# First weight roundings on ScalarE, recurrence constants beside HGRN, sample probabilities turned amid keys

### What does this kernel compute?

```python
def mixer_block(x, conv_buf, h0, pool_buf, s0, pos0, lb, p):
    z = jnp.einsum('btd,de->bte', x, p['w_in']) + p['b_in']
    u, v, yg, xb, c, q, f, i, go, gz = jnp.split(z, SPLIT_POINTS, axis=-1)
    o_a, v_rows = chunk_sgu(u, v, ...)
    xc, conv_new = causal_conv(xb, conv_buf, p['conv_w'], p['conv_b'])
    h, h_new = rg_lru(xc, h0, ..., p['lru_lambda'])
    o_b = jax.nn.gelu(yg) * h
    o_c, pool_new = pool_mixer(c, pool_buf, pos0, ...)
    o_d, s_new = hgrn2(q, f, i, go, s0, lb, p['hgrn_norm_g'])
    proj = jnp.einsum('btgc,gcd->btgd', stack([o_a, o_b, o_c, o_d]), p['w_branch'])
    gates = jax.nn.sigmoid(gz.reshape(B, T, N_BRANCH, D_MODEL))
    return jnp.einsum('btd,de->bte', jnp.sum(gates * proj, axis=2), p['w_out'])

def rg_lru(x, h0, w_r, b_r, w_i, b_i, lam):
    ...
    log_a = -LRU_C * r * jax.nn.softplus(-lam)
    a = jnp.exp(log_a)
    bx = jnp.sqrt(-jnp.expm1(2.0 * log_a)) * (i * xf)

def cross_attend(x, mem_k, mem_v, wq, wo):
    q = (x @ wq).reshape(B, T, X_HEADS, X_HDIM)
    s = jnp.einsum('bthd,bmhd->bhtm', q, mem_k) * (X_HDIM ** -0.5)
    o = jnp.einsum('bhtm,bmhd->bthd', softmax(s), mem_v)
    return o.reshape(B, T, D_MODEL) @ wo
```

### What was edited?

There are three parts. At the start ScalarE rounds the first four weight slices (one per token tile, behind that tile's standard deviation), and GpSimd keeps their subtractions; TensorE does half of a tile's product before it turns the next tile, and VectorE splits a turned tile before it normalises the next one. The RG-LRU constants (`rates`) leave the first convolution and are made in three pieces after the first three HGRN norms, on VectorE and ScalarE; the first convolution goes ahead of the fourth pool window, into a buffer of its own, and GpSimd's bias on `v` goes behind the first sigmoids. In the attention the turning of a sample's probabilities (`PT`), and ScalarE's copy of them, go between the second and third of the four pieces of the next keys (`KT`), and ahead of the wait for the values.

```diff
@@ -137,8 +137,10 @@
...
             low(f"S{item}")
-        if 3 <= item < ITEMS - 1:
-            for n in range(4):
+        for n in range(4):
+            if n == 2 and prompts < item <= ITEMS:
+                high(f"PT{item - 1}")
+            if 3 <= item < ITEMS - 1:
                 high(f"KT{item + 1}_{n}")
...
@@ -148,7 +150,6 @@
...
         elif prompts < item <= ITEMS:
-            high(f"PT{item - 1}")
             low(f"O{item - 1}")
...
@@ -221,6 +222,8 @@
...
         steps.append(step)
+        if step[1] == "norm" and step[2] < KW - 1:
+            steps.append(("lru", "rates", step[2]))
         done += weight.get(step[1], 1)
...
@@ -234,6 +237,8 @@
...
     for j in range(KW):
+        if j == KW - 1:
+            steps.append(("lru", "conv", 0))
         steps.append(("pool", "window", j))
...
@@ -241,7 +246,6 @@
...
             steps.append(("split", 2, j - 1))
-    steps.append(("lru", "conv", 0))
     steps.append(("split", 2, KW - 1))
...
@@ -438,7 +442,7 @@
...
         kdT = place("kdT", 47552, [P, 5, P])
-        conv_out = [tmp[:, 0], place("conv_odd", 47552, [P, T])[:]]
+        conv_out = [place("conv_even", 47552, [P, T])[:], tmp[:, 0]]
         s_pr = place("s_pr", 48192, [P, 4, P])
...
@@ -872,9 +877,15 @@
...
 
+            def first_weights_hi(n):
+                act.wait_ge(z_landed[n], 16)
+                act.activation(z_hi_of(n)[:], z_raw[n][:], ACT.Copy).then_inc(z_hi_first, 1)
+
             for t in range(NT + 1):
...
                     deviation(t, TILES[t])
+                if t < Z_RAW:
+                    first_weights_hi(t)
                 if 1 <= t <= NT:
...
@@ -943,6 +954,12 @@
...
             def lru(what, j):
+                if what == "rates" and j == 0:
+                    act.wait_ge(lr_c0, 1)
+                    act.activation(small[:, 4:8], small[:, 0:4], ACT.Exp, scale=-1.0).then_inc(lr_y, 1)
+                if what == "rates" and j == 1:
+                    act.wait_ge(lr_u, 1)
+                    act.activation(small[:, 0:4], small[:, 8:12], ACT.Ln).then_inc(lr_l, 1)
                 if what == "scan":
...
@@ -950,11 +967,6 @@
...
                     act.wait_ge(st_cols, KW + j)
-                if j == 0:
-                    act.wait_ge(lr_c0, 1)
-                    act.activation(small[:, 4:8], small[:, 0:4], ACT.Exp, scale=-1.0).then_inc(lr_y, 1)
-                    act.wait_ge(lr_u, 1)
-                    act.activation(small[:, 20:24], small[:, 8:12], ACT.Ln).then_inc(lr_l, 1)
                 for name, row, dst in ((f"rp{j}", PAR_BR, 1), (f"ip{j}", PAR_BI, 2)):
...
@@ -1066,9 +1078,9 @@
...
 
-            def keys_turned(item):
+            def keys_turned(item, parts):
                 if item < ITEMS and attention_item(item)[3]:
-                    for n in range(4):
+                    for n in parts:
                         copy_out(f"KT{item}_{n}", kv_t[attention_item(item)[2]][:, 2 * n:2 * n + 2, :], (0, 512))
...
@@ -1085,16 +1097,17 @@
...
 
-            keys_turned(0)
+            keys_turned(0, range(4))
             for item in range(ITEMS + 1):
-                keys_turned(item + 1)
+                keys_turned(item + 1, (0, 1))
+                if item > TP // P:
+                    copy_out(f"PT{item - 1}", pT[(item - 1) % 2][:, 0:2, :], (0, 256))
+                keys_turned(item + 1, (2, 3))
                 if item in (6, 8):
...
                         copy_out(f"PT{item - 1}{'ab'[s]}", pT[(item - 1) % 2][:, 4 * s:4 * s + 4, :], (0, 512))
-                elif item:
-                    copy_out(f"PT{item - 1}", pT[(item - 1) % 2][:, 0:2, :], (0, 256))
                 if item < TP // P:
...
@@ -1289,12 +1302,13 @@
...
             for t in range(NT + 1):
-                if t < NT:
-                    turn_tokens("xT", x_tok, t, ln_out, t + 1)
                 if t:
...
                     z_mm(("z", "i", t - 1, 0))
+                if t < NT:
+                    turn_tokens("xT", x_tok, t, ln_out, t + 1)
+                if t:
                     z_mm(("z", "i", t - 1, 1))
...
@@ -1532,13 +1546,13 @@
...
 
-            def turn_keys(item):
-                if item == ITEMS or not attention_item(item)[3]:
+            def turn_keys(item, parts):
+                if item >= ITEMS or not attention_item(item)[3]:
                     return
...
                 pe.wait_ge(k_landed[kset], 16 * (n // 3 + 1))
-                for n in range(4):
+                for n in parts:
                     ps, fu = acquire(pe, f"KT{item}_{n}")
...
@@ -1574,7 +1588,15 @@
...
                         m.then_inc(fu, 1)
-                    turn_keys(item + 1)
+                turn_keys(item + 1, (0, 1))
+                if TP // P < item <= ITEMS:
+                    it = item - 1
+                    pe.wait_ge(att_prob, it + 1)
+                    ps, fu = acquire(pe, f"PT{it}")
+                    for m2 in range(2):
+                        m = pe.transpose(ps[:, P * m2:P * m2 + P], prob[it % 2][:, 0, P * m2:P * m2 + P], ident)
+                    m.then_inc(fu, 1)
+                turn_keys(item + 1, (2, 3))
                 if item - 2 >= TP // P:
...
@@ -1589,12 +1611,7 @@
...
                     pe.wait_ge(v_landed[kset], 16 * v_use[kset])
-                pe.wait_ge(att_prob, it + 1)
                 if it >= TP // P:
-                    ps, fu = acquire(pe, f"PT{it}")
-                    for m2 in range(2):
-                        m = pe.transpose(ps[:, P * m2:P * m2 + P], prob[it % 2][:, 0, P * m2:P * m2 + P], ident)
-                    m.then_inc(fu, 1)
                     released(f"PT{it}")
...
@@ -1835,9 +1853,10 @@
...
                         dve.wait_ge(ld_first, 32)
-                    norm_apply(t, x_tok[0:TILES[t], t, :], lng, lnb, TILES[t], ln_out)
                 if t:
                     x_rest(t - 1)
+                if t < NT:
+                    norm_apply(t, x_tok[0:TILES[t], t, :], lng, lnb, TILES[t], ln_out)
             for k in range(4):
...
@@ -1997,33 +2016,38 @@
...
 
-            def lru_conv(j):
-                x = conv_out[j % 2]
-                if j == 0:
-                    lam = pc[:, PAR_LAM:PAR_LAM + 4]
-                    link(dve.tensor_scalar(small[:, 28:32], lam, -1.0, None, ALU.mult))
-                    dve.tensor_tensor(small[:, 0:4], small[:, 28:32], lam, ALU.max).then_inc(lr_c0, 1)
-
+            def lru_rates(n):
+                lam, less = pc[:, PAR_LAM:PAR_LAM + 4], small[:, 28:32]
+                ratio, tiny, log1p = small[:, 12:16], small[:, 38:42], small[:, 0:4]
+                if n == 0:
+                    link(dve.tensor_scalar(less, lam, -1.0, None, ALU.mult))
+                    dve.tensor_tensor(small[:, 0:4], less, lam, ALU.max).then_inc(lr_c0, 1)
+                elif n == 1:
                     dve.wait_ge(lr_y, 1)
...
                     dve.wait_ge(lr_u, 1)
-                    link(dve.tensor_scalar(small[:, 12:16], small[:, 8:12], -1.0, None, ALU.add))
-                    link(dve.tensor_scalar(small[:, 16:20], small[:, 12:16], 0.0, None, ALU.is_equal))
-                    link(dve.tensor_tensor(small[:, 12:16], small[:, 12:16], small[:, 16:20], ALU.add))
-                    link(dve.reciprocal(small[:, 12:16], small[:, 12:16]))
+                    link(dve.tensor_scalar(ratio, small[:, 8:12], -1.0, None, ALU.add))
+                    link(dve.tensor_scalar(tiny, ratio, 0.0, None, ALU.is_equal))
+                    link(dve.tensor_tensor(ratio, ratio, tiny, ALU.add))
+                    link(dve.reciprocal(ratio, ratio))
+                else:
                     dve.wait_ge(lr_l, 1)
-                    link(dve.tensor_tensor(small[:, 20:24], small[:, 20:24], small[:, 16:20], ALU.add))
-                    link(dve.tensor_tensor(small[:, 20:24], small[:, 20:24], small[:, 4:8], ALU.mult))
-                    link(dve.tensor_tensor(small[:, 20:24], small[:, 20:24], small[:, 12:16], ALU.mult))
-                    link(dve.scalar_tensor_tensor(small[:, 20:24], small[:, 28:32], 0.0, small[:, 20:24], ALU.max, ALU.add))
-                    dve.tensor_scalar(pc[:, 109:113], small[:, 20:24], -LRU_C, None, ALU.mult)
-                    dve.tensor_scalar(pc[:, 113:117], small[:, 20:24], LRU_C, None, ALU.mult).then_inc(lr_c0, 1)
+                    link(dve.tensor_tensor(log1p, log1p, tiny, ALU.add))
+                    link(dve.tensor_tensor(log1p, log1p, small[:, 4:8], ALU.mult))
+                    link(dve.tensor_tensor(log1p, log1p, ratio, ALU.mult))
+                    link(dve.scalar_tensor_tensor(log1p, less, 0.0, log1p, ALU.max, ALU.add))
+                    dve.tensor_scalar(pc[:, 109:113], log1p, -LRU_C, None, ALU.mult)
+                    dve.tensor_scalar(pc[:, 113:117], log1p, LRU_C, None, ALU.mult).then_inc(lr_c0, 1)
+
+            def lru_conv(j):
+                x = conv_out[j % 2]
                 xs = xpad[:, j, 3 + TP:].rearrange("p (b t) -> p b t", b=NSEQ)
...
                 dve.wait_ge(zeroed, 4)
```

(21 more changed lines are left out.)

### What did one profiled run look like?

How to read it: one execution, slowest core, us unless ns; L and a number is a source line. 1 busy time by engine, 2 the same in 40 slices (tenths; PEclk the granted TensorE clock), 3 DMA queues, 4 the chain that set the end, 5 groups by cost and what they waited for, 6 DMA issues and landing times.

```text
span 1388.0 us, 21409 instructions
## 1 busy us (share of the span) xinstructions
PE 1277.8 (92%) x8589; PEld 1167.7 (84%) x8589; DVE 789.7 (57%) x1051; ACT 567.6 (41%) x795; POOL 628.9 (45%) x829
## 2 busy tenths in 40 slices
PE   4999999999999799999999999888975999999985
PEld 4998989999989699999999889766964888888862
DVE  7237163462638777674221540333567799888856
ACT  1354522526331344251110011453044788888853
POOL 8598778876347556664565535110001000000052
PEclk9999999999999899999999999998976999999997
DMA  7553324332122222333437102466165899999972
GB/s 254 160 213 116 107 86 122 114 94 84 48 76 70 69 85 76 87 107 99 137 91 241 39 1 92 181 255 238 46 234 180 316 412 410 411 411 412 410 245 89
DMA packets 154967, 240.13 MB, mean 173 GB/s; under 512 B 7728, under 2 KB 112361, under 8 KB 146545
## 3 DMA queue, kind: packets, MB, share of 16 engines
q1 hardware_dynamic: 131616, 177.98, 36.7%
q0 software_dynamic: 15856, 51.53, 10.6%
q10 hardware_dynamic: 7393, 9.20, 1.9%
HBM read 218.80 MB, written 24.60 MB: 175 GB/s over the span
## 4 chain that ended last, share of the span: by engine, by line
PE 80%; DVE 6%; ACT 6%; POOL 3%; issue 3%; DMA 2%; SPq 0%; DVEq 0%; ACTq 0%; POOLq 0%
PE bank L1227 76%; POOL mixer_weights_lo L2513 2%; POOL mixer_weights_hi L2510 1%; ACT kv_t L819 1%; PE bank L1683 1%; PE bank L1252 1%; DVE tmp L1925 1%; DMA mixer_weights<-in_w_in_dram 1%; DVE tmp L1939 1%; DMA kv_v<-in_cache_mem_v_dram 1%; DVE tmp L1938 1%; PE bank L1691 0%; ACT L859 0%; PE bank L1546 0%; DMA yb<-expert_rows,ints 0%
## 5 line engine op out<-in xcount | busy, mean ns | idle before, releaser
L2189 DVE TENSOR_TENSOR expert_weights_lo<-expert_weights,expert_weights_hi 128x2048 fp32r<-128x2048 f32 x96 | 218.3, 2289 | 36.0 <-ACT expert_weights_hi L1118 34.9
L1118 ACT ACTIVATE expert_weights_hi<-expert_weights 128x2048 fp32r<-128x2048 f32 x96 | 182.5, 1915 | 15.2 <-PE bank L1227 15.2
L2513 POOL TENSOR_TENSOR mixer_weights_lo<-mixer_weights,mixer_weights_hi 128x256 fp32r<-128x256 f32 (+1 forms) x196 | 164.3, 868 | 4.3
L1227 PE MATMUL bank<-x_hi,gate_weights_hi 128*128 128x288 f32 x512 | 152.2, 297 | 0.3 <-ACT gate L978 0.3
L1227 PE MATMUL bank<-x_hi,gate_weights_lo 128*128 128x288 f32 x512 | 151.0, 295 | 0.0
L1227 PE MATMUL bank<-x_lo,gate_weights_hi 128*128 128x288 f32 x512 | 150.9, 295 | 0.0
L1227 PE MATMUL bank<-x_hi,mixer_weights_hi 128*128 128x288 f32 x448 | 136.0, 304 | 0.9 <-ACT q_all L859 0.9
L1227 PE MATMUL bank<-x_lo,mixer_weights_hi 128*128 128x288 f32 x448 | 133.0, 297 | 0.0
L1227 PE MATMUL bank<-x_hi,mixer_weights_lo 128*128 128x288 f32 x448 | 133.0, 297 | 0.0
L2510 POOL CAST mixer_weights_hi<-mixer_weights 128x256 fp32r<-128x256 f32 (+1 forms) x196 | 89.1, 496 | 96.1 <-PE bank L1227 75.7
L2702 POOL DMA_INDIRECT xg<-x_scratch,table x16 | 24.1, 1505 | 233.9 <-PE bank L1683 212.2
(11 more groups left out here) (457 smaller groups left out, 3515.0 us busy)
## 6 DMA issues: line engine op xcount, KB each, us to landing
expert_weights<-in_e_wg_dram SPq DMA_DIRECT2D x32, 1024.0 KB, 9.2
expert_weights<-in_e_wu_dram SPq DMA_DIRECT2D x32, 1024.0 KB, 9.3
expert_weights<-in_e_wd_dram SPq DMA_DIRECT2D x32, 1024.0 KB, 9.4
mixer_weights<-in_w_in_dram SPq DMA_DIRECT2D x36, 512.0 KB, 4.2
gate_weights<-in_w_in_dram SPq DMA_DIRECT2D x32, 512.0 KB, 4.5
branch_weights<-in_w_branch_dram SPq DMA_DIRECT2D x32, 256.0 KB, 4.0
kv_k<-in_cache_mem_k_dram POOLq DMA_DIRECT2D x8, 1024.0 KB, 7.5
kv_v<-in_cache_mem_v_dram POOLq DMA_DIRECT2D x8, 1024.0 KB, 6.0
```

The costliest lines, as they stand in the source:

```text
L1118: act.activation(w_hi[n % HIS][:], w_raw[n % RAW][:], ACT.Copy).then_inc(w_hi_done, 1)
L1227: return pe.matmul(out, lhsT, rhs, start=start, stop=stop)
L2189: dve.tensor_tensor(w_lo[n % RAW][:], w_raw[n % RAW][:], w_hi[n % HIS][:].bitcast(F32), ALU.subtract).then_inc(w_lo_done, 1)
L2513: ins = pool.tensor_tensor(z_lo[n % Z_RAW][:, cols], z_raw[n % Z_RAW][:, cols], z_hi_of(n)[:, cols].bitcast(F32), ALU.subtract)
```

### What were the times without the change?

| what | value |
|---|---|
| time, median of three | 1389.55 us (1386.19 to 1389.99) |
| the profiled execution | 1389.88 us, span 1388.0 us |
| busy share of the span | PE 92%, PEld 84%, DVE 57%, ACT 41%, POOL 45% |
| chain that ended last | PE 80%, DVE 6%, ACT 6%, POOL 3%, issue 3%, DMA 2% |
| ScalarE rounding of a 128x2048 tile, mean | 1,915 ns |

### Faster or slower?

The edit cost 0.57% of the run time.

The changed kernel takes 1397.45 us (median of 11) against 1389.11 us for the kernel before: slower, with a ratio of 1.0057 (95% interval 1.0042 to 1.0072), which is 7.9 us. The forecast was 1383 us, faster.

A forecast was written before the change was run, and what follows sets the result against it. The prediction took TensorE as the bound, with its waits on the chain that ended last. Start +5, constants and convolution -6, attention -5 made -6 us, so 1383 us, between 1374 and 1390 us.

The forecast's parts named there:

- The start costs time: Kernel start: the matmul on the fourth weight slice begins some 4.5 us later, clock may fall; +5 us.
- The constants and the convolution gain 6 us: First convolution and HGRN norms: -9 us from the closed gap, +2 and about 1 us against it; -6 us net.
- ScalarE waits for VectorE and loads tables after the HGRN norms, +2 us: HGRN heads: ScalarE's waits for VectorE and its table loads after the norms cost 2 us.
- with these gone and the convolution started earlier, most of the gap closes and the clock holds: -9 us: First convolution: without about 8 us of RG-LRU constants ahead, most of TensorE's idle gap closes, clock holds; -9 us.
- keep about 1 us: Convolution stretch: the later bias and the fourth pool window take back about 1 us of the gain.
- The attention gains 5 us: Attention: probabilities turned amid the keys are ready in time, ending value products' 0.68 to 1.62 us waits; -5 us.
- The prediction's strongest way to the other side: Start costs 9 us (cold clock), constants delay HGRN 5 us, value transfers hold pace; near 1393 us; slower given 0.10.

### Why was the prediction wrong?

**The start costs time: right.** The argument was that ScalarE's fourth rounding stands behind a deviation that VectorE reaches only after the second turned tile and the third normalisation, and that TensorE then starts on the slice near 33.7 us and perhaps with a lower clock; +5 us. It started at 33.64 us, the clock did fall (granted 0.50 for the next 5 us), and with the start's part alone the kernel took 1392.45 us against 1387.37, by the ratio of the repeated times (1.0042) +5.8 us. With the two late roundings moved ahead of the third deviation and all the rest of the change kept, the ratio went from 1.0057 to 0.9970: the loss lay in the order, not in giving the work to ScalarE.

**The constants and the convolution gain 6 us: wrong, and this is the step that failed.** Alone they lost 5.0 us (ratio 1.0036). The forecast was the sum of three terms. One came out where the convolution stayed in its place; the two costs set against it were far too small.

First, "ScalarE waits for VectorE and loads tables after the HGRN norms, +2 us". At the first norm ScalarE stood for 3.24 us, at the second it was delayed by 2.3 us. Behind each it works without a break up to the evictions that TensorE waits for: behind the second norm the wait of TensorE grew from 0.94 to 3.23 us, and in the next 5 us the granted clock was 0.50 instead of 1.00. In the kernel with this part alone, with the exponential and the logarithm moved beside the norms' own and nothing else changed, the time was 1385.75 us, a ratio of 0.9993 instead of 1.0036, and the heads' stretch 185.6 us instead of 191.9: the term was about 6 us, not 2.

Second, "with these gone and the convolution started earlier, most of the gap closes and the clock holds: -9 us". With the constants beside HGRN and the convolution left behind the fourth pool block, the long wait was gone (TensorE waited 0.82 us for the pool product and 1.28 for the recurrent one), and from the end of the last projections to the merge the trace shows 21.1 us where the kernel before has 30.4: -9.3 us. That kernel took 1381.72 us, a ratio of 0.9964. GpSimd's bias was moved in that run too, and no run tells the two moves apart.

Third, the later bias and the fourth window "keep about 1 us". With the convolution ahead of the fourth window, VectorE makes the two in a row, 14.8 us without taking any result of the merge out of TensorE's banks. TensorE ran out of work again and waited 7.67 us for the pool product, where it had waited 8.62 us for the recurrent one, and the clock fell again; the stretch was 28.4 us. The convolution's place cost 7.3 us, not 1. The forecast treated both moves as steps in the same direction: it counted the work taken off the path without looking at what it put in a row elsewhere.

Put together, +6 for ScalarE's pieces (by the times), -9.3 for the constants and +7.3 for the convolution's place (both by the traces) make +4 us, and the times with this part alone say +5.0.

**The attention gains 5 us: the mechanism right in its first half, the size off.** The samples' wait for ScalarE's copy went. The values and keys set the pace instead: the last values landed 8.2 us after their issue where it had been 7.3, and TensorE waited up to 3.72 us for them. The kernel before gave a sign of this, a wait of 3.48 us for the last values. In the traces the stretch is 2.9 us shorter on average; the times with this part alone (0.9996, interval 0.9975 to 1.0016) do not show a gain.

**The main cause.** The kernel is 8 us slower because two of the three parts lose 5 to 6 us each, the start by the place of ScalarE's roundings (+5.8 us alone) and the constants' part by ScalarE's two small pieces on the heads' path and by the convolution's place (+5.0 us alone), and because the attention's part gains at most some 3 us against them. The three parts measured alone add up to 1.0074, the whole is 1.0057 (1.0042 to 1.0072); with intervals of some 0.2% on each part that is no contradiction. No run made all three repairs at once. The prediction's strongest way to the other side (a cold clock at the start, a delayed HGRN chain, and transfers that hold the samples' pace, near 1393 us, at a chance of 0.10) had three of these mechanisms, and they came about; the loss by the convolution's place stood in none of its cases.

### What carries over to other kernels?

Before moving a small operation to another place in an in-order engine's list, ask what that engine does next and who waits for it: an exponential and a logarithm of 0.2 us each cost about 6 us here, because waits for VectorE and a table load came with them on the path. When work is taken from the engine that empties the accumulators, look at the longest run of its instructions that empties nothing, not at its sum: that run, not the busy share, set TensorE's wait (15.9 us made 8.62 us of waiting, 14.8 us made 7.7, 8.6 us made 1.28). And an order of two instructions can be worth more than the work in them: the same roundings lost 5.8 us behind a deviation, and with two of them ahead of it the whole change turned into a gain.

### What did the runs show of the hardware that was not expected?

The clock after one and the same wait was not the same. Ahead of the last projections TensorE waits 3.03 to 3.04 us for GpSimd in every trace; in a stretch of 10 us soon behind it the mean granted clock was 0.69 in the kernel before and 1.00 with the constants' part alone, and the same 408 matmuls then took 57.8 or 54.6 us. In the eight traces, one of each kernel, they took 54.6 us in three (the changed kernel, the one with two roundings ahead, the constants' part alone) and 57.7 us in five. The kernels with the constants' part alone and with the convolution put back differ in nothing that comes before this stretch, and showed 54.6 and 57.7 us (one execution each, on two chips); why is not known. Windows of both, the kernel before first:

```profile
core 0: us, PE busy (x) PEld busy (x) DVE busy (x) ACT busy (x) POOL busy (x), PEclk, DMA share, GB/s
380.00:390.00 10.00, 6.96 (x55) 6.57 (x55) 0.97 (x2) 0.00 (x0) 6.22 (x11) 0.96 0.27 79
390.00:400.00 10.00, 10.00 (x58) 9.47 (x57) 2.09 (x3) 4.68 (x9) 1.60 (x2) 0.69 0.01 2
```

```profile
385.00:395.00 10.00, 6.97 (x60) 6.76 (x59) 0.70 (x2) 0.00 (x0) 6.92 (x12) 1.00 0.28 79
395.00:405.00 10.00, 10.00 (x80) 9.33 (x79) 2.50 (x4) 7.55 (x13) 0.89 (x1) 1.00 0.01 2
```

So of the 5.0 us by which the stretch of the convolution is shorter in the trace of the changed kernel than in that of the kernel before, 3.1 lie in these matmuls and their clock, ahead of anything that the convolution's move touches. Single profiles can differ by several microseconds in this way, so that parts of half a per cent need repeated times, or a stretch whose clock is the same in both.

A table load stands between the norm's logarithm and the exponential behind it, and another between that exponential and the constants' logarithm, 1.28 us each; in the changed kernel's second norm they start at 252.83 and 254.83 us, with the exponential at 254.13 us between them. The Trainium skill's page "ScalarE: Activation LUTs", section "Table sets: the hidden batching unit", has a set that holds both functions, so that a logarithm and then an exponential need one load; this trace does not agree.

A VectorE instruction took 1.9 us longer beside one of GpSimd. In the run of the whole change with two roundings moved ahead of the third deviation, one step of a token tile's normalisation took 3.21 us, and the same step of another tile 1.28; it began 0.76 us behind the start of a GpSimd subtraction and ended 1.1 us behind its end:

```profile
18.41 2.89 POOL L2543 TENSOR_TENSOR mixer_weights_lo<-mixer_weights,mixer_weights_hi 128x1024 fp32r<-128x1024 f32 x1 [0.43 <-ACT mixer_weights_hi L882]
...
19.17 3.21 DVE L1829 SCALAR_TENSOR_TENSOR x_tok<-x_tok,small,lnb 128x1024 f32<-128x1024 f32 x1
...
27.56 1.28 DVE L1829 SCALAR_TENSOR_TENSOR x_tok<-x_tok,small,lnb 128x1024 f32<-128x1024 f32 x1
```

By the Trainium skill's page "SBUF — State Buffer", section "SBUF: two separate sides", the pair of ports that the two engines share is locked for a whole instruction and the other one blocks; the row agrees.

The same may lie in the stretch that decided the forecast. In the kernel before, four of the constants' operations on 128x4 elements took 1.20 to 1.25 us each while GpSimd added the bias (449.44 to 456.21 us), and those behind them 0.16 to 0.18 us: some 4 of the 8 us of constants lie above what such an operation takes elsewhere. With the constants' part alone, a copy of 128x15 elements took 0.17 us in the third pool window and 1.18 us in the fourth, with GpSimd busy for 4.22 of 4.30 us there. That GpSimd is the reason in these rows is not shown.
